# A factor per token moved from the operand of a projection to its results

**Trace summary.** How to read it: one execution, slowest core, us unless ns; L and a number is a source line. 1 busy time by engine, 2 the same in 40 slices (tenths; PEclk the granted TensorE clock), 3 DMA queues, 4 the chain that set the end, 5 groups by cost and what they waited for, 6 DMA issues and landing times. The chain is left out here.

```text
span 3066.5 us, 46307 instructions
## 1 busy us (share of the span) xinstructions
PE 2860.5 (93%) x16294; PEld 2736.0 (89%) x16294; DVE 1666.7 (54%) x2541; ACT 1225.2 (40%) x2135; POOL 512.6 (17%) x661
## 2 busy tenths in 40 slices
PE   4899998999999977989977999999999998999997
PEld 3899997888888867989866999999999998999997
DVE  6300002666666654225667788778877764544453
ACT  4211112444444423225535445545554543443432
POOL 5555300111111101212220000000011110010100
PEclk9999999999999978999997999999999998999999
DMA  3477522332333345545464444444434425544442
GB/s 127 176 258 255 189 75 80 94 90 89 88 90 92 95 136 188 168 151 183 138 218 160 156 171 172 163 166 171 166 127 170 171 99 193 171 152 133 134 152 79
DMA packets 228267, 451.28 MB, mean 147 GB/s; under 512 B 23296, under 2 KB 179520, under 8 KB 214336
## 3 DMA queue, kind: packets, MB, share of 16 engines
q1 hardware_dynamic: 221840, 403.99, 39.0%
q0 software_dynamic: 6336, 46.14, 4.1%
HBM read 330.80 MB, written 120.41 MB: 147 GB/s over the span
## 5 line engine op out<-in xcount | busy, mean ns | idle before, releaser
L495 PE MATMUL bank<-x_hi_ffn,pair_hi_ffn 128*128 128x346 f32 (+1 forms) x1848 | 596.0, 322 | 11.2 <-DVE x_lo_ffn L482 7.3
L496 PE MATMUL bank<-x_hi_ffn,pair_lo_ffn 128*128 128x346 f32 (+1 forms) x1848 | 595.7, 322 | 0.0
L497 PE MATMUL bank<-x_lo_ffn,pair_hi_ffn 128*128 128x346 f32 (+1 forms) x1848 | 595.1, 322 | 0.0
L137 PE MATMUL bank<-h_hi_sb,w_hi_sb 128*128 128x416 f32 x1400 | 512.8, 366 | 15.9 <-POOL h_lo_sb L253 15.2
L139 PE MATMUL bank<-h_lo_sb,w_hi_sb 128*128 128x416 f32 x1400 | 495.1, 354 | 0.0
L138 PE MATMUL bank<-h_hi_sb,w_lo_sb 128*128 128x416 f32 x1400 | 493.4, 352 | 0.0
L424 ACT ACTIVATE pair_hi_ffn<-pair_raw 128x512 fp32r<-128x512 f32 x448 | 280.7, 628 | 272.9 <-PE bank L497 269.8
L495 PEld LDWEIGHTS bank<-x_hi_ffn,pair_hi_ffn 128*128 128x128 f32 x1848 | 350.5, 190 | 13.7 <-DVE x_lo_ffn L482 8.6
L496 PEld LDWEIGHTS bank<-x_hi_ffn,pair_lo_ffn 128*128 128x128 f32 x1848 | 349.5, 189 | 0.0
L428 DVE TENSOR_TENSOR pair_lo_ffn<-pair_raw,pair_hi_ffn 128x512 fp32r<-128x512 f32 x448 | 307.0, 688 | 78.0 <-ACT pair_hi_ffn L424 64.4
L497 PEld LDWEIGHTS bank<-x_lo_ffn,pair_hi_ffn 128*128 128x128 f32 x1848 | 349.3, 189 | 0.0
(11 more groups left out here) (289 smaller groups left out, 4417.0 us busy)
## 6 DMA issues: line engine op xcount, KB each, us to landing
pair_raw<-w_ffn_sums SPq DMA_DIRECT2D x64, 1024.0 KB, 6.6
pair_raw<-w_ffn_in SPq DMA_DIRECT2D x64, 768.0 KB, 4.4
z<-z_stage_sb SPq DMA_DIRECT2D x175, 208.0 KB, 1.9
w_raw_out<-w_ffn_out SPq DMA_DIRECT2D x60, 512.0 KB, 3.5
src_raw_out<-act SPq DMA_DIRECT2D x55, 416.0 KB, 4.2
x_pre_sb<-w_ffn_in POOLq DMA_DIRECT2D x22, 1024.0 KB, 5.5
w_ffn_sums<-x_pre_sb POOLq DMA_DIRECT2D x22, 1024.0 KB, 4.6
w_raw_sb<-w_in SPq DMA_DIRECT2D x35, 512.0 KB, 4.2
```

The costliest lines, as they stand in the source:

```text
L137: pe.matmul(out, w_hi, x_hi, start=first, stop=False)
L495: pe.matmul(out, w_hi, x_hi, start=k == 0 and q < 4, stop=False, skip_group_check=True)
L496: pe.matmul(out, w_lo, x_hi, start=False, stop=False, skip_group_check=True)
L497: last = pe.matmul(out, w_hi, x_lo, start=False, stop=k == 3, skip_group_check=True)
```

**Timings so far.**

- time, median of 3 runs: 3070.52 us (3069.92 to 3071.05)
- the profiled execution: its time: 3068.38 us
- its span: 3066.5 us
- mean granted TensorE clock: 0.968 of full speed
- PE busy: 2860.5 us, 93%
- DVE busy: 1666.7 us, 54%
- ACT busy: 1225.2 us, 40%
- POOL busy: 512.6 us, 17%

**Task.**

```python
def rmsnorm(x, w):
    xf = x.astype(jnp.float32)
    y = xf * lax.rsqrt(jnp.mean(xf * xf, axis=-1, keepdims=True) + EPS) * w.astype(jnp.float32)
    return y.astype(x.dtype)
...
    z = h @ w_in
    q_a, k_a, v_a, r_a, g_a, q_b, k_b, v_b, gate_a, gate_b = _split(z, IN_SPLITS)
...
    merged = jax.nn.sigmoid(gate_a) * (o_a @ w_branch_a) + jax.nn.sigmoid(gate_b) * (o_b @ w_branch_b)
    return merged @ w_out, S_new, k_new, v_new
...
    m, S, k_new, v_new = token_mixers(rmsnorm(x, norm_mix_pre), S0, kbuf, vbuf, w_in, w_gate_up, b_gate,
                                      gla_norm, sinks, w_branch_a, w_branch_b, w_out)
```

**Patch.** The first stage splits x * w without the factor 1/rms and forms the products of both first tiles slice by slice as the split comes. The sum of squares moves from GpSimd to VectorE and its matmul behind each block's products; 1/rms is formed with Ln and Exp on ScalarE. VectorE, no longer ScalarE, takes the products of the 19 tiles from PSUM and multiplies them by 1/rms. The attention stage's copy is as before, so the gate tiles lie in z without the factor. 1/rms goes to DRAM and is loaded in the sample stage, and VectorE multiplies each pair of gate tiles by it in the merge stage, one step ahead, before the sigmoid.

```diff
-def norm_blocks(pg, sb, src, norm_w, tag):
...
             @block.sync
             def _(sp):
-                norm.sync(sp, 0)
+                def load_x(b, p):
+                    if b >= 2:
+                        sp.wait_ge(S["h_lo_ready"].sem, S["h_lo_ready"].count(KD * (b - 2) + 2 * (p + 1)))
+                        sp.wait_ge(S["squared"].sem, S["squared"].count(2 * (b - 2) + (p // 2 + 1)))
+                    rows = slice(2 * p, 2 * p + 2)
+                    sp.dma_start(x[b % 2][:, rows], xT[:, rows, tokens(b)]).then_inc(x_in[b % 2][p].sem, 16)
...
+                sp.dma_start(w[:], dram["norm_mix_pre"]).then_inc(S["norm_w_in"].sem, 16)
+                load_x(0, 0)
                 ws.load(sp, 0, 0, 0)
+                load_x(0, 1)
                 ws.load(sp, 1, 0, 1)
-                norm.sync(sp, 1)
+                for p in range(2, PAIRS):
+                    load_x(0, p)
+                for p in range(PAIRS):
+                    load_x(1, p)
                 for b in range(NB):
                     if b + 2 < NB:
-                        norm.sync(sp, b + 2)
-                    first_store(sp, b)
+                        for p in range(PAIRS):
+                            load_x(b + 2, p)
+                    first_store(b)
                     if b < 2:
                         ws.load(sp, b + 2, 1, b)
+                sp.wait_ge(S["rstd1_ready"].sem, S["rstd1_ready"].count(NB))
+                sp.dma_start(dram["rstd1"], rstd[:]).then_inc(S["rstd1_stored"].sem, 16)
...
             @block.scalar
             def _(act):
-                norm.square(act, 0)
+                def high(b):
+                    for k in range(KD):
+                        if k % 2 == 0:
+                            came = x_in[b % 2][k // 2]
+                            act.wait_ge(came.sem, came.count(16 * (b // 2 + 1)))
+                        nc.scalar.activation(h_hi[:, k, tokens(b)], x[b % 2][:, k], ACT.Copy, scale=w[:, k:k + 1]
+                                             ).then_inc(S["h_hi_ready"].sem, 1)
+                def square(b):
+                    for half in range(2):
+                        if b > 0:
+                            act.wait_ge(S["norm_added"].sem, S["norm_added"].count(TREE * b - half))
+                        nc.scalar.activation(sq[half][:], x[b % 2][:, 4 * half:4 * half + 4], ACT.Square).then_inc(S["squared"].sem, 1)
+                def root(b):
+                    act.wait_ge(S["norm_summed"].sem, S["norm_summed"].count(b + 1))
+                    nc.scalar.activation(rstd[:, tokens(b)], sums[:, :TB], ACT.Ln, bias=eps[:], scale=1.0 / D
+                                         ).then_inc(S["log_ms1"].sem, 1)
+                    act.wait_ge(S["log_ms1"].sem, S["log_ms1"].count(b + 1))
+                    nc.scalar.activation(rstd[:, tokens(b)], rstd[:, tokens(b)], ACT.Exp, scale=-0.5).then_inc(S["rstd1_ready"].sem, 1)
+                nc.scalar.preload_act_table_set("natural_log_exp_and_others")
+                act.wait_ge(S["norm_const_set"].sem, S["norm_const_set"].count(2))
+                act.wait_ge(S["norm_w_in"].sem, S["norm_w_in"].count(16))
                 ws.split_hi(act, 0, 0, 0)
                 ws.split_hi(act, 1, 0, 1)
-                norm.root(act, 0)
                 for b in range(NB):
-                    if b + 1 < NB:
-                        norm.square(act, b + 1)
-                    norm.high(act, b)
-                    if b + 1 < NB:
-                        norm.root(act, b + 1)
+                    high(b)
+                    square(b)
                     if b > 0:
-                        first_evacuate(act, b - 1)
+                        root(b - 1)
+                root(NB - 1)
                 ws.split_hi(act, 2, 1, 0, used=2 * NB - 1)
-                first_evacuate(act, NB - 1)
                 ws.split_hi(act, 3, 1, 1, used=2 * NB)
                 def body(n, pair, slot):
-                    for b in range(NB):
-                        evacuate(act, n, pair, slot, b, pg.bank[b], 0)
                     if not isinstance(n, int) or n + 2 < N_MIX:
                         ws.split_hi(act, n + 2, pair + 1, slot)
                 later_pairs_ahead(act, N_MIX, body)
             @block.gpsimd
             def _(pool):
-                norm.add(pool, 0)
-                for b in range(NB):
-                    if b + 1 < NB:
-                        norm.add(pool, b + 1)
-                    norm.low_last(pool, b)
-                norm.used(pool, NB)
-                sum_weights(pg, pool, [x[:].rearrange("p k t -> p (k t)")[:, 0:16 * P].rearrange("p (q c) -> p q c", q=4) for x in norm.x])
+                pool.wait_ge(S["h_lo_ready"].sem, S["h_lo_ready"].count(KD * NB))
+                pool.wait_ge(S["squared"].sem, S["squared"].count(2 * NB))
+                sum_weights(pg, pool, [t[:].rearrange("p k t -> p (k t)")[:, 0:16 * P].rearrange("p (q c) -> p q c", q=4) for t in x])
...
+                def low(b):
+                    for k in range(KD):
+                        dve.wait_ge(S["h_hi_ready"].sem, S["h_hi_ready"].count(KD * b + k + 1))
+                        v.scalar_tensor_tensor(h_lo[:, k, tokens(b)], x[b % 2][:, k], w[:, k:k + 1], h_hi[:, k, tokens(b)].bitcast(F32),
+                                               ALU.mult, ALU.subtract).then_inc(S["h_lo_ready"].sem, 1)
+                def add_squares(b):
+                    added = S["norm_added"]
+                    for half in range(2):
+                        dve.wait_ge(S["squared"].sem, S["squared"].count(2 * b + half + 1))
+                        v.tensor_tensor(sq[half][:, 0:2], sq[half][:, 0:2], sq[half][:, 2:4], ALU.add).then_inc(added.sem, 1)
+                    dve.wait_ge(added.sem, added.count(TREE * b + 2))
+                    v.tensor_tensor(sq[0][:, 0:2], sq[0][:, 0:2], sq[1][:, 0:2], ALU.add).then_inc(added.sem, 1)
+                    dve.wait_ge(added.sem, added.count(TREE * b + 3))
+                    if b > 0:
+                        dve.wait_ge(S["norm_summed"].sem, S["norm_summed"].count(b))
+                    v.tensor_tensor(acc[:], sq[0][:, 0], sq[0][:, 1], ALU.add).then_inc(added.sem, 1)
+                def first_evacuate(b):
+                    dve.wait_ge(S["rstd1_ready"].sem, S["rstd1_ready"].count(b + 1))
+                    for tile in range(2):
+                        dve.wait_ge(psum_full.sem, psum_full.count(2 * b + tile + 1))
+                        if (due := stored[tile].count(b * 16)) is not None:
+                            dve.wait_ge(stored[tile].sem, due)
+                        v.tensor_tensor(stage[tile][:], first_bank(b, tile)[:, :TB], rstd[:, tokens(b)], ALU.mult).then_inc(psum_read.sem, 1)
+                v.memset(ones[:], 1.0).then_inc(S["norm_const_set"].sem, 1)
+                v.memset(eps[:], EPS).then_inc(S["norm_const_set"].sem, 1)
+                dve.wait_ge(S["norm_w_in"].sem, S["norm_w_in"].count(16))
                 ws.split_lo(dve, 0, 0, 0)
                 ws.split_lo(dve, 1, 0, 1)
-                norm.vector(dve)
-                later_pairs(dve, N_MIX, lambda n, pair, slot: ws.split_lo(dve, n, pair, slot))
+                for b in range(NB):
+                    low(b)
+                    add_squares(b)
+                    if b > 0:
+                        first_evacuate(b - 1)
+                ws.split_lo(dve, 2, 1, 0)
+                first_evacuate(NB - 1)
+                ws.split_lo(dve, 3, 1, 1)
+                def body(n, pair, slot):
+                    for b in range(NB):
+                        s = (slot + b) % 2
+                        dve.wait_ge(psum_full.sem, psum_full.count(n * NB + (b + 1)))
+                        dve.wait_ge(stored[s].sem, stored[s].count(store_index(pair, slot, b) * 16))
+                        v.tensor_tensor(stage[s][:], pg.bank[b][:, :TB], rstd[:, tokens(b)], ALU.mult).then_inc(psum_read.sem, 1)
+                    if not isinstance(n, int) or n + 2 < N_MIX:
+                        ws.split_lo(dve, n + 2, pair + 1, slot)
+                later_pairs_ahead(dve, N_MIX, body)
             @block.tensor
             def _(pe):
...
-                norm.sum_rows(pe, 0)
+                def sum_rows(b):
+                    pe.wait_ge(S["norm_added"].sem, S["norm_added"].count(TREE * (b + 1)))
+                    if b > 0:
+                        pe.wait_ge(S["log_ms1"].sem, S["log_ms1"].count(b))
+                    nc.tensor.matmul(sums[:, :TB], ones[:], acc[:], start=True, stop=True).then_inc(S["norm_summed"].sem, 1)
+                pe.wait_ge(S["norm_const_set"].sem, S["norm_const_set"].count(2))
                 weights(1)
                 for b in range(NB):
-                    if b + 1 < NB:
-                        norm.sum_rows(pe, b + 1)
-                    norm.ready(pe, b)
-                    for tile in range(2):
-                        if (due := psum_read.count(2 * (b - 1))) is not None and tile == 1:
```

(106 more changed lines are left out.)

**Estimate beforehand.** TensorE was taken to bound the kernel nearly everywhere. Some 41 us gained in the norm and 44 us lost in the merge (27 plus about 17) gave 3 us slower, 3074 us, range 3052 to 3095 us.

**After the run.** The edit hardly moved the run time (-0.31%).

| | before | after |
|---|---|---|
| time, median of 8 runs each | 3070.20 us | 3061.55 us |
| ratio, with its 95% interval | | 0.9969 (0.9959 to 0.9979) |
| the profiled execution: its time | 3068.38 us | 3060.84 us |
| its span | 3066.5 us | 3059.1 us |
| mean granted TensorE clock | 0.968 | 0.969 |

The kernel became faster by 0.31%, about 9 us. The small sum hides two large terms, which the page's slices show: the first slice is fuller than before (8 tenths against 4), and the one from 1071 to 1147 us, in which the merge now begins, is emptier (5 against 7).

The account below looks back on a forecast made before the run.

Parts of the forecast that it names:

- The direction: Whole kernel: net near zero, 3 us slower; chances faster 0.32, within 0.2% 0.25, slower 0.43.
- a gain of 41 us in the first stage: Norm: products need only raw tokens, so the third weight tile starts at 73 to 76 us instead of near 116.
- a loss of 44 us in the merge: Merge: 27 us over 36 steps plus about 17 us at its start.
- the merge's ring: Merge: fetch of gates, scaling and parts close within one step, 5.3 us against 4.53, 27 us lost over 36 steps.
- a slow start: Norm: with five blocks and the third tile's split, part of the end near 73 to 76 us; no size of its own.
- the wait for square root, reciprocal and split: Norm, before the change: no product of a block starts until all three of that block are through.
- The start of the merge: First merge steps: gates come behind branch loads, 7.4 us from issue to use, waited out three times; about 17 us more.
- The rival of the forecast: Merge: ring leaves TensorE idle 14%, its granted clock falls part of the time, kernel takes 3100 us; no separate chance given.

**Why the prediction was wrong: two terms that nearly cancel, both mis-sized.**

**The direction.** The forecast was 3 us slower, 3074 us, the difference of a gain of 41 us in the first stage and a loss of 44 us in the merge. Measured were 3061.55 us, a ratio of 0.9969 (0.9959 to 0.9979). The time lies in the stated range of 3052 to 3095, but on the other side: the kernel became about 9 us faster. The main cause: the rebuilt first stage gives 47.1 us (the kernel with the gates' factor left out took 3023.70 us against 3070.82 of before), and the scaling of the gates one step ahead takes 37.9 of them back. The steps that failed are the size of the first stage's gain and the size of the merge's ring, each by about 8 us and both to the slow side. That the time still lies in the range says nothing for the forecast: the range was wide enough for either sign.

**The gain of the first stage** was forecast too small. The forecast set the first product near 13 us (11.48 measured) and each of the five blocks of tokens at about 10 us (9.76 measured). To the 63 us of these it added 10 to 13 us for "a slow start" and for the split of the third weight tile, the first that all tokens meet at once, and so put its start at 73 to 76 us. It started at 66.38. The two things together took 6 us: TensorE stood idle for 3.68 us before the third tile, and at the start matmuls came at half pace, 0.35 us apart until about 16.5 us and 0.19 after, which is 2 to 3 us. So the allowance came from no row and is the term that was mis-sized; with the two smaller misses it made the gain 41 us where about 49 were measured.

**Why the first stage gains** was told only in part. The forecast named the wait for square root, reciprocal and split. When the products were made to wait for 1/rms again, with all else as changed, the kernel took 3080.20 us: of the lead of about 49 us at the third tile 18.3 went, and some 31 stayed. In that kernel the split of the tokens still needs no 1/rms, while before the change it stood behind the root and the reciprocal. So the 31 us hold both what became cheaper or moved (no reciprocal, no sums on GpSimd) and the split that was set free, and how they divide isn't shown. Of them 13.1 us were there at the first product (23.12 us against 36.25) and 18 came in the five blocks. Before, the middle blocks began 21.9 and 21.7 us apart, and TensorE waited 26.4 us for GpSimd's sums, 17.1 of them for the very first, and 15.2 us for its last low part. With four additions a block put back on GpSimd (before there were seven) the time was 3067.05 us, 5.5 more, so GpSimd's sums by themselves are a small part once the products wait for no 1/rms. A part of the old blocks was the clock: the products of three of them took 12.1, 11.4 and 11.0 us at a granted clock of 0.75, 0.80 and 0.84, behind idle stretches, against 9.1 us at 1.00. In the first two TensorE then waited 4.7 and 4.6 us for GpSimd's sum, so at least there the slower clock was hidden.

**The ring in the merge** was seen rightly: VectorE, in order, scales the gates of step b+1 before it forms the parts of step b (the products times the gates), and these gates are fetched only after the parts of step b-1. With the one call moved into the step's own turn the kernel took 3026.31 us, 35.2 less with the same work, and the step went back to 4.53 us. So work was not the price, though VectorE has 41 us more of it (40 passes of 1.02 us); the order of its waits was. The DMA sits in the ring with the largest share: in the steady merge a fetch is 2.98 us from its issue to the scaling. The Trainium skill, "DMA: Bandwidth & Descriptors", section "Anatomy of one DMA — SWDGE (gpsimd) path", states for a transfer issued by GpSimd some 2.0 us of fixed cost and bytes over 436 GB/s on top. For one gate tile of 213 KB that makes about 2.5 us as an estimate, and the trace has a median of 2.5 us from issue to landing, on another queue (SyncE's).

**The size of the ring** was 5.3 us a step in the forecast, over 36 steps, so 27 us of loss; measured were 18.7. This is the second step that failed, again by 8 us and to the same side. The ring's own terms, 3.15 us from the end of the parts to the gates, 1.0 for the scaling and 1.09 for the parts, add up to 5.24 and were rounded up. In the steady merge they were 3.14, 0.94 and 1.08 us, and nearer its end the first was 2.99; 34 steps began 5.18 us apart on the mean, against 4.53 before. The last step took 1.1 us, as its gates were scaled already and its product was ready, where the forecast charged it a full turn. That is about half of the miss. A term that is multiplied by 36 wants no rounding up, and the last turn of a ring wants a look of its own.

**The start of the merge** was forecast at 17 us more, for three fetches behind branch loads that VectorE waits out; measured were 17.5 us, with three waits of 8.1 to 8.6 us.

**Not forecast:** the lead shrinks from about 49 us at the third tile to 45.7 at the merge, though TensorE's work between the two is the same. About 2 us of it come right behind the idle 3.68 us, after which matmuls ran at half pace. The windows of the change's timeline (from:to us, length, then busy us of PE, PEld, DVE, ACT and POOL, PEclk, DMA share, GB/s) show it:

```profile
66.30:68.00 1.70, 1.62 (x8) 1.59 (x9) 1.70 (x3) 0.00 (x0) 0.24 (x1) 0.88 0.68 267
68.00:70.00 2.00, 2.00 (x7) 1.92 (x6) 0.27 (x1) 0.00 (x0) 1.91 (x3) 0.50 1.14 446
70.00:72.00 2.00, 2.00 (x9) 1.94 (x9) 0.00 (x0) 0.00 (x0) 1.92 (x2) 0.75 1.00 237
72.00:80.00 8.00, 8.00 (x44) 7.93 (x44) 1.18 (x2) 0.00 (x0) 3.54 (x5) 1.00 0.78 309
```

The granted clock was 0.50 of full speed, which is 1.2 GHz, from 68 to 70 us, and back at 2.4 GHz from 72. The Trainium skill, "TensorE: Matmul & The Clock Gate", section "Part 1: The HAM clock gate (the "warmup" mystery)", says that the throttled state is the default and activity releases it, and the trace agrees: the pace fell behind 3.68 us of idling and rose again as the products went on. The rival of the forecast, a clock that falls in the merge from the ring's short gaps (3100 us), did not come about: from 1170 to 1345 us TensorE was busy 164.72 of 175 us at a granted clock of 1.00. The remaining 2 us or so lie in the attention and the sample stage, and what caused them stays open; so do the 2 us by which the lead shrinks behind the merge. Neither is more than executions of one kernel differ by (3068.46 to 3071.05 us before the change).

**What to carry to other kernels.**

Work that is done one step ahead on an in-order engine is a wait one step ahead: before placing it, ask what releases its input, and if that is the engine's own last step, the fetch, the work and the step form a ring, here some 5.2 us against 4.53, where the same work in its own turn was nearly free (2.6 us of 37.9). A factor that a product does not need can be moved behind it. But the wait of the products for it was only some 18 of the 49 us here, and a run that puts this wait alone back tells it from the rest that was rebuilt around the factor. Where a forecast is a small difference of two large terms, take each from rows with no padding: two errors of 8 us to the same side turned the sign here.

**What the runs showed of the hardware.**

A VectorE pass with two inputs in SBUF is held up by GpSimd's additions: the 40 passes for the low parts had a mean of 646 ns with GpSimd idle and 1304 ns beside it, with a median still at 647 ns and the longest at 2394. So single passes were held up, by up to 1.75 us where a GpSimd pass of 832 columns took 2.2 us, rather than all running slower. Passes with one input in PSUM kept their length, 583 and 575 ns. The Trainium skill, "SBUF — State Buffer", section "Who interferes with whom", says that two SBUF inputs contend with a GpSimd instruction that reads SBUF, that the shared ports are an exclusive lock, and that a pass with at most one SBUF input doesn't contend, outside VectorE's 2-port modes; the passes here agree. In the kernel before, where GpSimd worked beside it, the passes of 416 columns over two SBUF tensors had a mean of 873 ns.

The clock column is not the whole story of TensorE's pace: from 11.5 to 15 us of the change it says 1.00, while the matmuls come 0.35 us apart (7 from 13 to 15 us), as they do at 0.50 from 68 to 70 us; only from about 16.5 us do they come 0.19 apart.
